# A streaming-encoder block on 8 cores: half of the FFN's halo products on VectorE, a twentieth weight slot, an earlier start of the weight stream, and a second key block in the first part

## The chip, the cores and the metric

The kernel runs on all 8 cores of one Trainium2 chip, in one launch. Every core computes 64 of the 512 tokens (and the two tokens ahead of them, its halo) and reads all weights itself; no core waits for another. The metric is the device time in microseconds of the slowest core. Weights and activations are float32 in HBM.

## The reference, cut to what matters

```python
mod = silu(c) @ w_mod + b_mod                       # 6 vectors of 2048
h = rms_norm(x, g_pre_mix) * (1 + scale_m) + shift_m
p = h @ w_in                                        # r, k, v, decay, iclr, gate, q_lat, kv_lat, k_rope
y = concat([rwkv7_mixer(p[..., :RWKV_COLS]), mla_mixer(p[..., RWKV_COLS:])])
x = x + gate_m * rms_norm(y @ w_out, g_post_mix)
h = rms_norm(x, g_pre_ffn) * (1 + scale_f) + shift_f
u = h @ w_ffn_up                                    # 2048 -> 2 * 5632
uc = conv_b + conv_w[2] * u + conv_w[1] * shift1(u) + conv_w[0] * shift2(u)
gate, val = split(uc)
x = x + gate_f * rms_norm((gelu(gate) * val) @ w_ffn_down, g_post_ffn)
```

The RWKV state runs forward over all tokens, so each core carries the whole prefix through the mixer (T = 512 columns, padded at the front), and only its own 64 tokens and the 2 halo tokens through the attention's queries, the output projection and the FFN. The depthwise convolution of width 3 is what needs `u` of the two halo tokens too.

## The kernel before, in words

**First part.** `w_mod` (96 units of 1 MB) is summed on VectorE, one unit for each output column (`sum_mod`, L798). The first 32 units give shift and scale of `h`, so the 16 blocks of `h` come one by one (`made` on ScalarE, `mask` L804 and `low_part` L808 on VectorE). Behind each block TensorE runs `first_part(n)` (L1107 for the core's own columns, L1111 for four products over all 512 tokens: decay/iclr latents, the keys and the values of head pair 0). Their weights are the pieces, one DMA for each block, in a ring of three.

**Mixer.** There are 8 head pairs. While pair p is solved (`pair`, on all engines), TensorE fills its gaps with the products of keys and values for pair p+2 (`product(f, x)`, L1134: 96 products a stage, each unit of 24 products from a weight unit of 0.5 MB that ScalarE rounds, L605, and GpSimd subtracts, L581), and VectorE sums 8 units of `w_mod`. Ahead of pair 0 stage 1 (keys and values of pair 1) is run with all that pair 0 needs: on TensorE `product(1, x)` with `decay`, `small`, `iclr`, `spread` and `rk_sum` between; on VectorE `keys(0)`, `values(0)`, `own_r`, `norm`, `normed_keys` (L859), `kept_keys` (L866), `a_tile` (L883), `k_tile` (L890), `b_tile` (L896) and `r_tile` (L900). Pair 0 begins on TensorE (L1079) when these are there. In the last pair the fill is the query latent, from 8 units `q_raw`.

**SP's queue.** SP issues nearly all DMAs, in one program order: the first part's pieces and mods, units, mods, the query units, then `w_q` (3 MB, L568) and `w_k` (L569) when all mods are summed, then in the attention `w_v` (L1510) and the stream. A transfer that has to wait for its buffer holds up all behind it on SP.

**The stream.** From the output projection on the weights are a stream of 148 units of 1 MB (`load_stream`, L1412): 16 of `w_out`, then for g in 0..10 8 units of `w_up` and 4 of `w_down` (those of group g-1 behind the up units of group g). Unit n goes to slot n mod 19: 8 slots lie over `h`, 3 over the ring of the pieces, 8 over the work area (of these, 11 to 13 over the attention's `w_q`, 14 over `w_k`, 15 over `w_v`). Unit n is issued when unit n-19 has been used.

**Attention and projection.** `stage_attention` takes the query's up-projection (L1544, waits for `w_q`), absorbs `w_k` (L1578), then scores and softmax by five tiles, with one unit of `w_out` between tiles (`project_unit`, L1427 for the own tokens and L1430 for the halo). The group norm of the RWKV result is written over `y_rwkv` (L1744).

**FFN.** For each group TensorE runs 8 up units: 4 matmuls for the own tokens (L1917) and 4 for the halo (L1923, 32 stationary columns, of which two are tokens that count), then 2 down units (L1844), the transposes of `u` (L1932, L1935) and 2 more down units. ScalarE copies `u`, starts the convolution (L2000) and takes the gelu; VectorE adds the other taps (L2072, L2099) and multiplies gate and value (L2083).

## Time and profile before

| | us |
|---|---|
| median of 3 runs | 1136.26 (1134.61 to 1161.22) |
| the profiled execution, its own time | 1135.97 |
| its span on the slowest core (5) | 1134.2 |
| spans of the other cores | 1118.0 to 1127.5 |
| TensorE busy, share of the span | 1025.1 (90%) |
| VectorE, ScalarE, GpSimd busy | 540.9, 306.2, 109.3 |
| DMA | 310.91 MB, mean 274 GB/s |

The time is that of the slowest core, and lies 1.8 us above its span. Stages of core 5, from the start of its span: first part to about 181, stage 1 to 210, eight pairs to 644, attention to 727, the rest of the output projection and the norms to 770, FFN to 1125, end. In the timelines "x8" counts records; a float32 matmul has two.

### The profile page before, as it was taken

What the parts mean: (1) busy time and instruction counts of PE and PEld (TensorE: products, weight loads), DVE (VectorE), ACT (ScalarE), POOL (GpSimd) and SP (SyncE); (2) the same over time, 40 slices, a digit from 0 to 9 for tenths busy, and PEclk for the clock granted to TensorE, in tenths of its full rate; (3) what the DMA queues carried; (4) which work ended last, traced back from release to release, by engine and by line L of the source; (5) the groups of instructions that cost most, each with busy time, mean ns of one, the idle gap of its engine ahead of it and who ended that gap; (6) DMA issues with size and microseconds to landing.
All of it is one profiled execution on the core that took longest, in us unless ns stands there. A gap on an engine that the chain in (4) does not pass through costs nothing. (4 is left out here: it accounts for less than half of the span.)

```text
span 1134.2 us, 22107 instructions; the slowest of 8 cores (1118.0 to 1134.2 us)
## 1 busy us (share of the span) xinstructions
PE 1025.1 (90%) x9854; PEld 542.9 (48%) x9854; DVE 540.9 (48%) x875; ACT 306.2 (27%) x596; POOL 109.3 (10%) x53
## 2 busy tenths in 40 slices
PE   4578779999999999899997899979999999999995
PEld 1234336777777776676774474433222222222221
DVE  6666674877878786568688461020111111111002
ACT  3311115434344434243432231111211111111102
POOL 0311102212122120111120000000000000000000
PEclk9889889999999999799999899999999999999998
DMA  9999995347465656445438799998999999999996
GB/s 286 324 323 342 345 342 186 143 178 244 171 212 194 241 184 206 163 166 199 170 135 334 234 339 365 324 354 291 315 342 344 338 340 344 335 341 345 338 341 246
DMA packets 47512, 310.91 MB, mean 274 GB/s; under 512 B 5300, under 2 KB 5300, under 8 KB 15160
## 3 DMA queue, kind: packets, MB, share of 16 engines
q1 hardware_dynamic: 46552, 306.86, 78.5%
q10 hardware_dynamic: 864, 2.62, 0.7%
q8 instruction: 78, 1.28, 0.4%
q14 instruction: 18, 0.15, 0.1%
HBM read 308.41 MB, written 1.05 MB: 273 GB/s over the span
## 5 line engine op out<-in xcount | busy, mean ns | idle before, releaser
L798 DVE CUSTOM_DVE_ANT_0 work<-work,vec 128x2048 f32<-128x2048 f32 x96 | 242.5, 2531 | 43.0 <-DMA work<-in_w_mod 42.9
L1134 PE MATMUL bank<-h_hi,w_parts 128*128 128x512 f32 x512 | 187.9, 431 | 1.8 <-DVE z L785 1.8
L2072 DVE SCALAR_TENSOR_TENSOR ff_conved<-ff_ut,vec,ff_conved 128x64 f32<-128x64 f32 x88 | 24.5, 278 | 302.6 <-ACT ff_conved L2000 302.1
L581 POOL TENSOR_TENSOR w_parts<-w_raw,w_parts 128x1024 fp32r<-128x1024 f32 x32 | 80.8, 2525 | 355.7 <-ACT w_parts L605 355.7
L1134 PEld LDWEIGHTS bank<-h_hi,w_parts 128*128 128x128 f32 x512 | 95.3, 193 | 26.1 <-issue 9.7
L1134 PE MATMUL bank<-h_lo,w_parts 128*128 128x512 f32 x256 | 107.4, 420 | 0.0
L1107 PE MATMUL bank<-piece,work 128*128 128x320 f32 x128 | 50.3, 549 | 38.8 <-DVE work L804 38.8
L1917 PE MATMUL bank<-stream_h,ff_h 128*64 128x512 f32 x328 | 79.3, 604 | 1.7 <-DMA stream_h<-in_w_up 1.6
L1984 ACT ACTIVATE ff_u<-bank 128x512 f32<-128x512 f32 x11 | 6.6, 598 | 246.6 <-PE bank L1923 246.6
L1917 PE MATMUL bank<-work,ff_h 128*64 128x512 f32 x264 | 63.8, 604 | 1.0 <-DMA work<-in_w_up 1.0
L1111 PE MATMUL bank<-work,piece 128*128 128x512 f32 x128 | 60.8, 620 | 0.0
L1107 PEld LDWEIGHTS bank<-piece,work 128*128 128x128 f32 x128 | 28.9, 236 | 62.6 <-DVE work L804 40.3
L1134 PEld LDWEIGHTS bank<-h_lo,w_parts 128*128 128x128 f32 x256 | 49.4, 193 | 11.8 <-issue 3.1
L972 DVE TENSOR_TENSOR z<-bank,con 128x512 f32<-128x512 f32 x40 | 27.7, 692 | 47.9 <-PE bank L1087 47.9
L725 ACT ACTIVATE work<-bank 128x512 f32<-128x512 f32 x40 | 23.9, 599 | 92.3 <-PE bank L1237 72.9
L1917 PEld LDWEIGHTS bank<-stream_h,ff_h 128*64 128x64 f32 x328 | 20.2, 136 | 58.1 <-issue 50.3
L1844 PE MATMUL bank<-work,ff_hid 128*64 128x512 f32 x176 | 41.1, 601 | 4.7 <-DMA work<-in_w_down 3.1
L614 ACT ACTIVATE work<-z,mod,gs 128x512 f32<-128x512 f32 x16 | 13.0, 814 | 115.4 <-DVE gs L928 111.2
L1079 PEld LDWEIGHTS bank<-z 64*64 64x64 f32 x1792 | 32.4, 142 | 24.5 <-issue 15.3
L1923 PE MATMUL bank<-stream_h,ff_h 128*32 128x512 f32 x328 | 43.7, 605 | 0.0
L1079 PE MATMUL bank<-z 64*64 64x64 f32 x1792 | 39.2, 232 | 3.2 <-ACT z L720 3.2
L1111 PEld LDWEIGHTS bank<-work,piece 128*128 128x128 f32 x128 | 26.5, 207 | 28.7 <-issue 27.0
(318 smaller groups left out, 1452.8 us busy)
## 6 DMA issues: line engine op xcount, KB each, us to landing
work<-in_w_mod SPq DMA_DIRECT2D x96, 1024.0 KB, 7.7
stream_h<-in_w_up SPq DMA_DIRECT2D x41, 1024.0 KB, 24.1
work<-in_w_up SPq DMA_DIRECT2D x33, 1024.0 KB, 19.9
work<-in_w_down SPq DMA_DIRECT2D x22, 1024.0 KB, 30.0
w_raw<-in_w_in SPq DMA_DIRECT2D x32, 512.0 KB, 6.3
stream_h<-in_w_down SPq DMA_DIRECT2D x15, 1024.0 KB, 24.9
piece<-in_pieces SPq DMA_DIRECT2D x16, 896.0 KB, 11.8
stream_ring<-in_w_up SPq DMA_DIRECT2D x14, 1024.0 KB, 24.1
```

The source lines that it names most:

```text
L581: pool.tensor_tensor(m["w_lo"][:, u % 2, :], m["w_raw"][:, u % 2, :], m["w_hi"][:, u % 2, :].bitcast(F32), ALU.subtract).then_inc(s["lo_re ...
L725: act.activation(dst, chunks(b_even), ACT.Copy).then_inc(s["tre"], 1)
L798: dve.tensor_tensor_reduce(buf[:, u % MSLOTS, :], buf[:, u % MSLOTS, :], silu[:], 1.0, vec(m, "b_mod", c), ALU.mult, ALU.add, accum_out=m[ ...
L972: dve.tensor_tensor(crossed(tq), blocks(r_step), on_all(f"m{LEVELS[l]}"), ALU.mult).then_inc(s["t"], 1)
L1079: mm = pe.matmul(out_, lhsT[HALF[h], c, :], rhs[HALF[h], c, :], start=start, stop=start or c >= NCH - 2)
L1107: pe.matmul(bank[3 + j][:, 0:OCOLS], h[:, OWN], w[:, j * OCOLS:(j + 1) * OCOLS], start=n == 0, stop=n == KD - 1)
L1111: mm = pe.matmul(b[:], w[:, at_:at_ + P], h, start=n == 0, stop=n == KD - 1)
L1134: mm = pe.matmul((b_k if j < 2 else b_v)[:], w[:, u % 2, i * P:(i + 1) * P], h[:, k_, :], start=k_ == 0 and n % 3 == 0, stop=k_ == KD - 1 ...
L1844: mm = pe.matmul(bank[c // 2][HALF[c % 2], :], lhs, unit(n)[:, cols(c)], start=first, stop=last)
L1917: pe.matmul(bank[U[g % 2]][HALF[v], :], h2[:, 2 * i + par, HALO:N], unit(n)[:, cols(2 * par + v)], start=i == 0 and par == 0, stop=i == UP ...
L1923: mm = pe.matmul(bank[UH[g % 2]][QUARTER[c], :], h2[:, 2 * i + c // 2, 0:QT], unit(n)[:, cols(c)], start=i == 0, stop=i == UPU - 1)
L2072: dve.scalar_tensor_tensor(out=conved[:, v, j % 4, :], in0=ut[:, v, j % 4, HALO - 1:N - 1], scalar=conv(n, 4 * v + 1), in1=conved[:, v, j ...
```

## The change

Four things.

1. **The first part takes the keys of pair 1 too.** The pieces are 15 x 128 columns wide in place of 14, `first_part` has a fifth product over all tokens (to bank 6; the own columns go to three banks of 512, 512 and 256 columns in place of four of 320), and the first two units of `w_in` are gone. Stage 1 keeps 48 of its 96 products (values only), and the small steps of pair 0 are interleaved more closely among them. VectorE's order at that place changes: the values of pair 0 ahead of its keys, and `keys(1)` between `k_tile(0)` and `b_tile(0)`; TensorE waits for it (`kv` 3) before pair 0.
2. **The stream over `h` starts in the last period.** The 8 units of `w_out` in the slots over `h` are issued in `stage_mix`, when the last stage's units are used and `h_own` is made, ahead of `w_q` and `w_k`.
3. **A twentieth slot.** It lies where `y_rwkv` was kept; the group norm's result goes to a tile of its own (`y_normed`), and the slot is loaded when it is there (`gn_scaled` 5).
4. **VectorE sums half of the halo products.** For groups 1 to 10 the first 4 of the 8 up units have no halo matmuls. VectorE multiplies each row of the unit with the halo token's value of that row and adds, into `acc[0]` and `acc[1]` (one for each halo token, 128 x 1024): 16 instructions a group of 1024 columns. Four matmuls with a constant (`token`) then sum `acc` over the partitions and add it to the halo's bank. The accumulators lie over constants that only the mixer reads (the constants are put in another order for it) and over a scratch tile of twice the size. A unit's slot is free when both engines are done with it (SP waits for `acc` too).

```diff
-PIECE = OWN_COLS + 4 * P
+PIECE = OWN_COLS + 5 * P
-SLOTS = H_SLOTS + RING_SLOTS + WORK_SLOTS
+SLOTS = H_SLOTS + RING_SLOTS + WORK_SLOTS + 1
...
+        m["y_normed"], at = mem.put("y_normed", [P, NPAIR, NT_OWN], F32, at)
+        last_slot, _ = mem.put("stream_last", [P, SUNIT], F32, at + 64)
...
             for j in (6, 7):
                 load_q(j)
 
+            sp.wait_ge(s["unit_used"], stage_unit(LAST_STAGE, 0))
+            sp.wait_ge(s["h_own"], 1)
+            for n in range(H_SLOTS):
+                load_stream(sp, m, d, n)
+
             sp.wait_ge(s["mod_summed"], MODS)
             sp.dma_start(wq[:], d["w_q"]).then_inc(m["loaded_q"], 16)
...
-            for x in range(6):
+            for x in range(48, 54):
                 product(1, x)
...
-            for n in range(AT_WQ):
+            for n in range(H_SLOTS, AT_WQ):
                 load_stream(sp, m, d, n)
...
             load_stream(sp, m, d, AT_WK)
+            sp.wait_ge(s["gn_scaled"], 5)
+            load_stream(sp, m, d, SLOTS - 1)
...
+        def on_vector(g):
+            return 0 if g == 0 else 4
...
+                if n - SLOTS in sums_done:
+                    sp.wait_ge(s["acc"], sums_done[n - SLOTS])
                 load_stream(sp, m, d, n)
...
+                    if i >= on_vector(g):
+                        for c in range(4):
+                            mm = pe.matmul(bank[UH[g % 2]][QUARTER[c], :], h2[:, 2 * i + c // 2, 0:QT],
+                                           unit(n)[:, cols(c)], start=i == on_vector(g), stop=g == 0 and i == UPU - 1)
                     mm.then_inc(m["used"], 1)
+                if g:
+                    pe.wait_ge(s["acc"], sums_before(g + 1))
+                for c in range(4 if g else 0):
+                    mm = pe.matmul(bank[UH[g % 2]][QUARTER[c], :], con(m, "token", HALO * QT)[:, c // 2 * QT:(c // 2 + 1) * QT],
+                                   acc[c // 2][:, cols(c % 2)], start=False, stop=True)
...
+            def halo_sums(g, units):
+
+                for i in units:
+                    n = up_unit(g, i)
+                    wait_stream(dve, m, n)
+                    for par in range(2):
+                        for t in range(HALO):
+                            before = sums_done[n] - 4 + 2 * par + t
+                            w, column = unit(n)[:, 2 * par * T:2 * (par + 1) * T], h2[:, 2 * i + par, t:t + 1]
+                            if i == 0 and par == 0:
+                                if g > 1:
+                                    dve.wait_ge(s["acc_used"], g - 1)
+                                dve.tensor_scalar(acc[t], w, column, None, ALU.mult).then_inc(s["acc"], 1)
+                            else:
+                                dve.wait_ge(s["acc"], before - 1)
+                                dve.scalar_tensor_tensor(out=acc[t], in0=w, scalar=column, in1=acc[t],
+                                                         op0=ALU.mult, op1=ALU.add).then_inc(s["acc"], 1)
+
             for g in range(FGROUPS):
+                if g + 1 < FGROUPS:
+                    halo_sums(g + 1, range(2))
...
+                if g + 1 < FGROUPS:
+                    halo_sums(g + 1, range(2, 4))
```

SP's queue at the end of the mixer, before: the last query units, `w_q` and `w_k`, and the stream only behind the stage's end.

```order
L507 DMA work<-in_w_mod 128x2048 x3
L493 DMA q_raw<-in_w_in 128x1024 x2
L568 DMA work<-in_w_q 128x6144
L569 DMA work<-in_w_k 128x2048
L340 UNCONDITIONAL_BRANCH
L1506 UNCONDITIONAL_BRANCH
L1508 DMA z<-in_late 2x512
L1509 DMA work<-in_early 2x528
L1510 DMA work<-in_w_v 128x2048
L1412 DMA stream_h<-in_w_out 128x2048 x8
```

The same place now:

```order
L516 DMA work<-in_w_mod 128x2048 x3
L502 DMA q_raw<-in_w_in 128x1024 x2
L1426 DMA stream_h<-in_w_out 128x2048 x8
L580 DMA work<-in_w_q 128x6144
L581 DMA work<-in_w_k 128x2048
L348 UNCONDITIONAL_BRANCH
L1520 UNCONDITIONAL_BRANCH
L1522 DMA z<-in_late 2x512
L1523 DMA work<-in_early 2x528
L1524 DMA work<-in_w_v 128x2048
```

Eight transfers of 1 MB have moved from behind `w_v` to ahead of `w_q`.

VectorE ahead of pair 0, before (L859 is `normed_keys`, L866 `kept_keys`, L883 `a_tile`, L890 `k_tile`, L896 `b_tile`, L900 `r_tile`, the two pairs L783/L785 at the end `keys(1)` and `values(1)`):

```order
L859 SCALAR_TENSOR_TENSOR z<-z,vec,bank 128x512
L866 TENSOR_TENSOR z<-z 128x512
L871 SCALAR_TENSOR_TENSOR work<-work,vec,z 128x66
L876 SCALAR_TENSOR_TENSOR z<-z 128x512
L883 SCALAR_TENSOR_TENSOR z<-z 128x512
L890 TENSOR_TENSOR z<-z 128x512
L896 SCALAR_TENSOR_TENSOR z<-z 128x512
L900 TENSOR_TENSOR work<-work 128x66
L904 TENSOR_TENSOR work<-bank,work 128x66
L783 TENSOR_SCALAR z<-bank,omm 128x512
L785 SCALAR_TENSOR_TENSOR z<-bank,vec,z 128x511
```

Now, with the same steps under their new line numbers:

```order
L870 SCALAR_TENSOR_TENSOR z<-z,vec,bank 128x512
L877 TENSOR_TENSOR z<-z 128x512
L882 SCALAR_TENSOR_TENSOR work<-work,vec,z 128x66
L887 SCALAR_TENSOR_TENSOR z<-z 128x512
L894 SCALAR_TENSOR_TENSOR z<-z 128x512
L901 TENSOR_TENSOR z<-z 128x512
L794 TENSOR_SCALAR z<-bank,omm 128x512
L796 SCALAR_TENSOR_TENSOR z<-bank,vec,z 128x511
L907 SCALAR_TENSOR_TENSOR z<-z 128x512
L911 TENSOR_TENSOR work<-work 128x66
L915 TENSOR_TENSOR work<-bank,work 128x66
```

`keys(1)` has moved from behind the last step that pair 0 waits for to ahead of `b_tile`.

In the FFN, where nothing stood on VectorE between the product of gate and value of one group (L2083) and the first tap of the next (L2072), now sixteen instructions stand: eight for units 2 and 3 of the next group, then eight for units 0 and 1 of the group after it.

## Rows read from the trace of the kernel before

**Rows 1.** Span and granted clock of the slowest core.

```profile
core 5: 1134.2 us, clock 0.959
```

**Rows 2.** Windows of core 5: stretch, busy by engine, granted clock, DMA share, GB/s.

```profile
800.00:900.00 100.00, 100.00 (x554) 27.56 (x556) 11.64 (x52) 15.15 (x41) 0.00 (x0) 1.00 0.99 337
1110.00:1120.00 10.00, 8.27 (x43) 3.03 (x43) 3.74 (x17) 3.75 (x11) 0.00 (x0) 1.00 1.01 424
```

**Rows 3.** The chain that ended last, its end: start, us, what.

```profile
1092.70 30.39 DMA work<-in_w_down
1123.14 1.96 PE bank L1844 x8
```

**Rows 4.** The same chain where the FFN begins, and two down steps a group apart.

```profile
769.86 1.87 PE bank L1917 x8
771.73 1.00 PE bank L1923 x8
...
818.33 3.58 PE bank L1844 x16
...
849.63 3.58 PE bank L1844 x16
```

**Rows 5.** Window at the FFN's first units, columns as in rows 2.

```profile
770.00:774.00 4.00, 4.00 (x23) 0.93 (x20) 0.48 (x3) 1.55 (x6) 0.00 (x0) 1.00 0.26 47
```

**Rows 6.** VectorE's timeline, the end of group 0's convolution.

```profile
800.76 0.43 DVE L2083 TENSOR_TENSOR ff_hid<-ff_conved 128x256 f32<-128x256 f32 x1 [0.77 <-ACT ff_conved L2003]
```

**Rows 7.** SP's timeline at the end of the mixer.

```profile
624.25 0.90 SPq L493 DMA_DIRECT2D q_raw<-in_w_in  x2
638.72 0.33 SPq L568 DMA_DIRECT2D work<-in_w_q  x1
...
647.91 5.43 SPq L1412 DMA_DIRECT2D stream_h<-in_w_out  x8
```

**Rows 8.** DMA issues with KB each and median us from issue to landing.

```profile
work<-in_w_q SPq DMA_DIRECT2D x1, 3072.0 KB, 12.1
...
work<-in_w_k SPq DMA_DIRECT2D x1, 1024.0 KB, 15.9
work<-in_w_v SPq DMA_DIRECT2D x1, 1024.0 KB, 11.0
```

**Rows 9.** Windows around the start of the attention, columns as in rows 2.

```profile
632.00:636.00 4.00, 4.00 (x27) 1.58 (x26) 4.00 (x4) 1.22 (x6) 0.00 (x0) 1.00 0.14 57
...
648.00:652.00 4.00, 4.00 (x11) 2.59 (x11) 1.45 (x5) 2.29 (x4) 0.00 (x0) 0.50 0.91 291
```

**Rows 10.** TensorE's timeline, the query's up-projection.

```profile
655.00 7.36 PE L1544 MATMUL bank<-z,work 128*128 128x66 f32 x64
```

**Rows 11.** The first part: a window (columns as in rows 2), VectorE, TensorE.

```profile
100.00:130.00 30.00, 24.33 (x59) 12.45 (x58) 19.84 (x24) 5.34 (x8) 4.38 (x4) 0.89 1.00 345
...
169.77 2.35 DVE L798 CUSTOM_DVE_ANT_0 work<-work,vec 128x2048 f32<-128x2048 f32 x1
...
171.56 3.60 PE L1111 MATMUL bank<-work,piece 128*128 128x512 f32 x8
```

**Rows 12.** TensorE ahead of pair 0: last 24 products of stage 1, then pair 0.

```profile
204.31 0.48 PE L1134 MATMUL bank<-h_hi,w_parts 128*128 128x512 f32 x1
...
209.76 0.40 PE L1134 MATMUL bank<-h_hi,w_parts 128*128 128x512 f32 x1
210.09 1.16 PE L1079 MATMUL bank<-z 64*64 64x64 f32 x64
```

**Rows 13.** VectorE and GpSimd ahead of pair 0.

```profile
201.12 2.57 DVE L866 TENSOR_TENSOR z<-z 128x512 f32<-128x512 f32 x1
...
204.53 0.68 DVE L883 SCALAR_TENSOR_TENSOR z<-z 128x512 f32<-128x512 f32 x1
...
205.74 2.89 DVE L896 SCALAR_TENSOR_TENSOR z<-z 128x512 f32<-128x512 f32 x1
...
200.74 2.40 POOL L581 TENSOR_TENSOR w_parts<-w_raw,w_parts 128x1024 fp32r<-128x1024 f32 x1 [7.16 <-ACT w_parts L605]
```

More of the change, by code:

```diff
@@ L462, in stage_unit @@
         def stage_unit(f, j):
-            return 4 * (f - 1) + j
+            return 4 * (f - 1) + j - 2
         def piece_slot(n):
@@ L539, in _ @@
                     sp.dma_start(d["tables"], tables[:]).then_inc(s["kept"], 16)
-            for j in range(2):
+            for j in range(2, 4):
                 load_unit(stage_unit(1, j))
@@ L543, in _ @@
                 load_low(q)
-            for j in range(2, 4):
-                load_unit(stage_unit(1, j))
             for u in range(2 * KD, 2 * KD + MSLOTS):
@@ L693, in _ @@
             rounded(KD - 1)
-            round_unit(stage_unit(1, 0))
+            round_unit(stage_unit(1, 2))
             act.wait_ge(s["block_used"], KD)
-            for n in range(4):
-                act.activation(own[:, n * OCOLS:(n + 1) * OCOLS], bank[3 + n][:, 0:OCOLS], ACT.Copy).then_inc(s["own"], 1)
-            round_unit(stage_unit(1, 1))
+            for n, of in enumerate(OCOLS):
+                act.activation(own[:, of], bank[3 + n][:, 0:of.stop - of.start], ACT.Copy).then_inc(s["own"], 1)
+            round_unit(stage_unit(1, 3))
             act.wait_ge(s["lat"], 1)
@@ L710, in _ @@
             exponents(0)
-            for f, j in ((1, 3), (2, 0), (2, 1)):
-                round_unit(stage_unit(f, j))
+            for j in range(2):
+                round_unit(stage_unit(2, j))
             def pair(p):
@@ L955, in _ @@
             k_tile(0)
+            keys(1)
             b_tile(0)
@@ L958, in _ @@
             own_bonus(0)
-            keys(1)
             values(1)
@@ L1105, in first_part @@
                 w, h = m["piece"][slot], tmp[:, n % 4, :]
-                for j in range(4):
-                    pe.matmul(bank[3 + j][:, 0:OCOLS], h[:, OWN], w[:, j * OCOLS:(j + 1) * OCOLS], start=n == 0,
+                for j, of in enumerate(OCOLS):
+                    pe.matmul(bank[3 + j][:, 0:of.stop - of.start], h[:, OWN], w[:, of], start=n == 0,
                               stop=n == KD - 1)
-                for j, b in enumerate((b_odd, b_even, b_k, b_v)):
+                for j, b in enumerate((b_odd, b_even, b_k, b_v, bank[6])):
                     at_ = OWN_COLS + j * P
@@ L1193, in _ @@
             mm.then_inc(s["gd_turned"], 1)
-            for x in range(6, 24):
+            for x in range(54, 58):
                 product(1, x)
@@ L1198, in _ @@
             decay(0)
-            for x in range(24, 36):
+            for x in range(58, 64):
                 product(1, x)
@@ L1823, in up_unit, with sums_before @@
             return KD + g * UPU + max(g - 1, 0) * DNU + i
+        def on_vector(g):
+            return 0 if g == 0 else 4
+        def sums_before(g):
+            return sum(4 * on_vector(e) for e in range(g))
+        sums_done = {up_unit(g, i): sums_before(g) + 4 * (i + 1) for g in range(FGROUPS) for i in range(on_vector(g))}
         def down_unit(g, i):
@@ L1916, in _ @@
                         for v in range(2):
-                            pe.matmul(bank[U[g % 2]][HALF[v], :], h2[:, 2 * i + par, HALO:N],
-                                      unit(n)[:, cols(2 * par + v)], start=i == 0 and par == 0,
+                            mm = pe.matmul(bank[U[g % 2]][HALF[v], :], h2[:, 2 * i + par, HALO:N],
+                                           unit(n)[:, cols(2 * par + v)], start=i == 0 and par == 0,
                                       stop=i == UPU - 1 and par == 1)
@@ L2132 @@
     pieces = np.concatenate([w[:, :1024], w[:, lo[2]:lo[3]], w[:, lo[0]:lo[1]], rope_lo, w[:, lo[1]:lo[2]], rope_hi,
[L2133 removed]
+                             w[:, 1024:1024 + P], w[:, 2048:2048 + P], w[:, 1024 + P:1024 + 2 * P]], 1).reshape(KD, P, PIECE)
     parts = []
     for p in range(1, NPAIR):
[L2136 removed]
+        parts += [w[:, g * 1024 + p * P:g * 1024 + (p + 1) * P] for g in range(1 if p > 1 else 2, 3)]
     parts += [w[:, lo[4]:lo[5]]]
```

71 lines of the change are left out of this document (39 added, 32 removed).

## The prediction, as it went on record

> **What bounds the kernel now.** Read in this order: the cores, the busy shares by stage, the chain that ended last, then the waits of the stage that this chain comes from.
>
> The slowest core is core 5 [rows 1]. In the FFN TensorE is busy throughout and so is the DMA: from 800 to 900 us both stand at their full share, at 337 GB/s [rows 2]. Two engines at 100% do not tell which one ends the kernel; the chain does. Its end is a transfer of `w_down`, behind which TensorE has 1.96 us left [rows 3]. So the last group waits for the DMA, and what TensorE saves in the FFN is taken off a side that has room at the end.
>
> The rate of the DMA is fixed, so what sets its end is when it could begin. At 770 us its share falls to 0.26 [rows 5]: all 19 slots are full, and the next unit can be issued only when the FFN's first up unit has been used, at 771.73 + 1.00 = 772.7 [rows 4]. Units 0 to 34 are in by then. The other 113 of the 148 land by 1123.1 [rows 3], so 350.4/113 = 3.10 us a unit. **The end is the start of the FFN plus the units that are then still missing times 3.1 us.** TensorE needs less: an up unit takes 1.87 + 1.00 = 2.87 us (the own and the halo matmuls, start to start), two down units 3.58, a group of 12 units 849.63 - 818.33 = 31.3 [rows 4], against 37.2 for the DMA. I read the four parts of the change against this sentence.
>
> **The change part by part.**
>
> *Halo sums.* TensorE loses 4 x 1.00 us a group and gets one set of four matmuls back, 1.0: 28.4 us a group in place of 31.3, some 29 us over ten groups. All of it lies on the side that has room: the DMA still needs 37.2. Worth 0; TensorE only begins to wait for transfers earlier (it works off 20 units at 2.37 us each against 3.10, so it has caught up some 200 us into the FFN). VectorE gets 16 instructions of 1024 columns a group. No row shows one; an instruction with 512 columns and two inputs in SBUF takes 0.68 us [rows 13], one pass over 2048 columns 2.35 [rows 11], so between 1.17 (half of the latter) and 1.36 (twice the former). I take 1.2, since of the 0.68 a part is paid once an instruction: 19 us a group, beside some 4 for the convolution (VectorE is busy 11.64 of 100 us in rows 2). That is 23 of 37 us: it fits.
>
> What it does cost is slots, at one place. `halo_sums(1, 2..3)` stand behind the convolution of group 0, so the slots of up units 2 and 3 of group 1 come free not when TensorE is done with them (from 795.4 on 1.87 us a unit, so at 801 and 803) but at 806 and 811: the convolution of group 0 ends at 801.2 [rows 6], then 4.8 us a unit. SP issues in order, and just then the DMA has nothing in store. It stands idle for some 4 us there, against 1 before: +2.5 (0 to +5).
>
> *Twentieth slot.* At the FFN's start 36 units are in, 112 missing: -3.1. The other end is 0, if the queue were still loading the 36th when the FFN begins.
>
> *Stream over h in the last period.* The idle DMA at 632 to 636 us (share 0.14, [rows 9]) is filled. But its end is not set by how early the slots over `h` are full. What the move sets is the place of `w_q` in the queue. The last query units are issued at 624.25, `w_q` at 638.72, and the stream units only at 647.91 [rows 7]; `w_q` took 12.1 us [rows 8] and landed at 650.8. TensorE starts on it at 655.00 without a wait [rows 10]: 4.2 us of slack. Now 8 MB go ahead of it. The queue is free of mods and query units at about 632, 8 x 3.1 = 24.8 us take it to 656.8, and `w_q` (3 MB) needs 9.3 more and some 0.5 to land: 666.6 to 667. TensorE waits 12 us at L1544, and everything behind it to the FFN's start moves by as much; TensorE has hardly a gap between 650 and 755. That the queue keeps its order: `w_k`, issued right behind `w_q`, landed 4 us after it (15.9 in place of 12.1), and `w_v` 11.0 us after its issue just ahead of the stream, while eight stream units stood behind them [rows 7, 8]; units that took a share would have held both up by more.
>
> The Trainium skill says in "DMA: Bandwidth & Descriptors", section "Queues, rings and completion order", that each engine takes descriptors in ring order, but that completion is not first in, first out. By the first half the wait is the 12 us above; by the second alone `w_q` could land as early as before, and the sum would lose the wait and the clock term below: 1135. The three landings of rows 8 agree with the first half.
>
> After a wait the clock is lower: behind the short gap at the start of the attention it was granted at 0.50 (the 1.2 GHz level) in the window from 648 to 652 [rows 9]. With the same 5 us behind a wait of 12, half of these go to work that needs twice the time: +2.5 (0 to +5).
>
> *Second keys in the first part.* The blocks of the first part come at the pace of the DMA: its share is 1.00 at 345 GB/s, TensorE's 24.33 of 30 us [rows 11]. The wider pieces add 64 KB each, 1.05 MB over 16, at 345 GB/s 3.0 us. The last two blocks run on TensorE back to back, and each gets a fifth product of 3.60/4 = 0.9 us [rows 11]: 1.8. So the first part ends 4.8 us later. In return stage 1 has 48 products less. A product takes (209.76 - 204.31)/23 = 0.237 us [rows 12], so TensorE needs 11.4 us less. But VectorE's chain ends as late: `b_tile` at 208.63 [rows 13], pair 0 at 210.09 [rows 12]. This chain gets shorter only where it waits for TensorE: `small(0)` stands behind 16 products in place of 36, -4.7. `keys(1)` comes into it, two passes over 512 columns of some 0.7 us: +1.5 (0.68 for one in rows 13). Two of its instructions took 2.57 and 2.89 us where others of their size took 0.68, both while GpSimd worked (200.74 to 203.14 for the first) [rows 13]; with the new order I expect one or two such meetings, so 0 to -2. Chain: -3.2 to -5.2; with the first part's +4.8 the net is between -0.4 and +1.6, and wider by what a stage that is laid anew can do, -4 to +3. I take 0.
>
> The Trainium skill, "SBUF — State Buffer", section "Who interferes with whom", has it that a VectorE instruction with two inputs in SBUF waits out a whole GpSimd instruction, which rows 13 show (2.57 us beside 2.40). By this rule each meeting costs 2 us; if the new order leaves two of them the sum stands at 1149, if it leaves none at 1147 or a little below it.
>
> **Sum**, against the profiled execution: 1135.97 + 12 (wait for `w_q`) + 2.5 (clock) - 3.1 (slot) + 2.5 (slots held by VectorE) + 0 (front) + 0 (TensorE in the FFN) = 1149.9; I say 1149. The profiled execution and the median of the runs (1136.26) differ by 0.3.
>
> **The rivals.**
>
> *A, forecast: `w_q` behind the stream, 1149.* Its own range is 1141 to 1157 (12 ± 2, and the bounds of the small terms).
>
> *B, the queue decides, so the earlier start is a gain: 1126, not slower than before.* If the slots did not matter and only bytes in the queue did, the idle time filled at 632 to 640 (7 us) and at 770 (3 us) would come off the end, whatever TensorE waits for. For it: a DMA share of 1.00 over hundreds of microseconds [rows 2], and 424 GB/s when other cores had ended, so one core's idle time speeds up the others. Against: the 0.26 at 770 [rows 5], which shows the slots full already with 19, and 12 us later they are full all the more. The point from which it decides: the DMA has no idle slice between 700 us and the FFN's first unit.
>
> *C, no wait: 1135.* `w_q` lands in time, and slot and held slots cancel.
>
> *D, the FFN's pace falls on an engine: 1165 and above.* Waiting for the DMA 23% of the time, TensorE may get the lower clock; an up unit at half the clock costs 4.7 us against 3.1. With a third of the last 50 units so, and not made good, that is 17 x 1.6 = 27 us, on top of A less some overlap. For it: the 0.50 of rows 9 after idle time. Against: between 1110 and 1120 us TensorE was busy 83% at clock 1.00 [rows 2], and once it falls behind it has no more idle time. The same price if each of VectorE's instructions took over 2 us.
>
> *E, the front pays: 1142.* All of TensorE's 11.4 us count, less 4.8. Against: the chain of rows 13.
>
> **How the numbers follow.** A 0.60, B 0.11, C 0.09, D 0.12, E 0.08. The range is 1131 to 1164: it leaves out a part of B and of D. A measurement of this kernel tells about 2% (23 us) from no change: faster needs under 1113.5, slower over 1159. Faster 0.03 (a large B); slower: D and the upper edge of A, 0.17; within 2%: 0.80.
>
> **What would show it.** Right: TensorE waits some 12 us for `w_q` at its first L1544 matmul (L1560 in the new file) on every core; the DMA share falls below one half in some slices between 700 us and the FFN, and once more some 30 us into the FFN; the FFN's first up unit is used 12 to 16 us later than 772.7, and last landing minus that time is 345 to 352 us; pair 0 starts within 3 us of 210.09; 16 VectorE instructions a group of 1.17 to 1.36 us. Wrong: no wait at L1544 (C); a wait, but a DMA without idle time and an earlier end (B); a clock under 0.9 for long stretches after 950 us (D); pair 0 at 203 or earlier (E).

## The result, and the profile after

The changed kernel takes 1158.46 us (median of 4 runs, 1157.67 to 1160.29), the kernel before 1135.43 (median of 4). The ratio is 1.0212, with a 95% interval of 1.0189 to 1.0235: slower by some 24 us. The forecast was 1149. In some executions of any of the kernels the cores of one die have a lower granted clock and take longer (1161.22 us for one of the four before); ratios and intervals leave these out, medians do not.

Spans of three of the cores after, with the granted clock; in the profile of before they were 1120.0, 1134.2 [rows 1] and 1121.1 us:

```profile
core 0: 1143.2 us, clock 0.961
...
core 5: 1154.3 us, clock 0.961
...
core 7: 1156.2 us, clock 0.951
```

All eight cores are later. The slowest core of one execution is partly chance: core 5 was slowest before because its eight pairs took 16 us longer than any other core's, with a lower granted clock between 400 and 600 us. So the stretches below are means over the eight cores, from the start of the first matmul of each kind in their profiles ("first part" is the last matmul of its last block, "pair 7" the last start of the triangular products L1091 in the last pair, "attention" the first start of L1553, "QN" the first matmul of the query's up-projection L1560, the one that waits for `w_q`, "QN last" the last matmul of that group). One profiled execution stands behind each row.

```
us, mean of 8 cores  first part  to pair 0  to pair 7  to attention  to QN  to QN last  to FFN  to end   span
before                    180.2       29.9      393.2          37.1    1.0         7.1   106.6   369.5  1124.7
after                     186.6       26.8      394.0          38.5   13.8        13.5   108.7   368.8  1150.6
```

Of the 25.9 us, 12.8 are the wait for `w_q`, 6.4 the first QN group, 2.1 what follows it, 3.3 stand at pair 0, 2.2 between pair 0 and the attention, and -0.7 in the FFN (rounded each).

**The wait for `w_q`.** Waits of TensorE on core 5 from 205 to 790 us (engine, line, who ended it: us, times, longest):

```profile
PE bank L1560 <- DMA work<-in_w_q: 12.5, 1, 12.5
PE bank L1091 <- DVE work L911: 4.4, 1, 4.4
```

SP's issues on the same core:

```profile
618.22 4.64 SPq L1426 DMA_DIRECT2D stream_h<-in_w_out  x8
633.26 0.33 SPq L580 DMA_DIRECT2D work<-in_w_q  x1
```

and the time of this transfer from issue to landing, where it was 12.1 us before [rows 8]:

```profile
work<-in_w_q SPq DMA_DIRECT2D x1, 3072.0 KB, 29.5
```

It is issued 15 us behind the eight units and lands at 633.26 + 29.5 = 662.8. The transfer kept its turn behind them: `w_k`, issued behind it, took 32.3. The first half of the rule that the prediction took from the Trainium skill, "DMA: Bandwidth & Descriptors", section "Queues, rings and completion order" (descriptors are taken in ring order), agrees with that; the early landing that the prediction worked out from its second half alone did not come.

Behind the wait the stream meets full slots, since TensorE uses them later. Two windows of core 5 (columns as in rows 2), in which the kernel before had a DMA share of 0.98 and 0.85:

```profile
710.00:720.00 10.00, 10.00 (x51) 4.07 (x51) 2.32 (x6) 1.74 (x5) 0.00 (x0) 1.00 0.43 149
720.00:730.00 10.00, 10.00 (x72) 5.56 (x70) 0.63 (x2) 2.05 (x6) 0.00 (x0) 1.00 0.45 158
```

**The clock behind the wait.** TensorE on core 5 (start, us, engine, line, what), and its windows (columns as in rows 2):

```profile
649.27 1.07 PE L1553 MATMUL bank<-z,con 64*64 64x512 f32 x2
662.79 13.92 PE L1560 MATMUL bank<-z,work 128*128 128x66 f32 x64 [12.46 <-DMA work<-in_w_q]
676.51 2.07 PE L1565 MATMUL bank<-z,con 128*128 128x264 f32 x4
678.51 4.09 PE L1571 MATMUL bank<-z,work 128*64 128x66 f32 x64
```

```profile
660.00:670.00 10.00, 7.21 (x34) 7.21 (x34) 0.00 (x0) 0.07 (x1) 0.00 (x0) 0.50 0.97 333
670.00:680.00 10.00, 10.00 (x59) 9.12 (x59) 0.87 (x1) 1.67 (x4) 0.00 (x0) 0.56 0.56 220
680.00:690.00 10.00, 9.52 (x92) 8.09 (x91) 7.72 (x10) 4.61 (x9) 0.00 (x0) 1.00 0.51 160
```

The same 64 matmuls took 7.36 us before [rows 10]. The granted clock stands at 0.50 (the 1.2 GHz level) through the whole group and through the next one (2.07 us against 1.11), 16 us of work; only the third, at 4.09 against 3.95, is at its old pace.

**Pair 0.** The last first-part block starts 6.4 us later, pair 0 3.3 us. VectorE's and GpSimd's rows on core 5 ahead of it (start, us):

```profile
208.27 2.89 DVE L894 SCALAR_TENSOR_TENSOR z<-z 128x512 f32<-128x512 f32 x1
211.09 0.68 DVE L901 TENSOR_TENSOR z<-z 128x512 f32<-128x512 f32 x1
...
213.32 1.70 DVE L907 SCALAR_TENSOR_TENSOR z<-z 128x512 f32<-128x512 f32 x1
214.95 0.21 DVE L911 TENSOR_TENSOR work<-work 128x66 f32<-128x66 f32 x1
```

```profile
208.06 2.55 POOL L593 TENSOR_TENSOR w_parts<-w_raw,w_parts 128x1024 fp32r<-128x1024 f32 x1 [14.66 <-ACT w_parts L617]
212.13 2.35 POOL L593 TENSOR_TENSOR w_parts<-w_raw,w_parts 128x1024 fp32r<-128x1024 f32 x1 [1.52 <-ACT w_parts L617]
```

and the windows of that core, ahead of pair 0 and behind it:

```profile
210.00:215.00 5.00, 0.90 (x4) 0.38 (x3) 4.86 (x6) 1.78 (x2) 2.96 (x2) 0.96 0.30 107
215.00:220.00 5.00, 4.69 (x83) 3.48 (x84) 4.23 (x12) 0.18 (x1) 0.00 (x0) 0.50 0.34 108
```

TensorE is now idle for the last 4.4 us ahead of pair 0, where in the kernel before it had products up to 209.76 [rows 12], and starts pair 0 at 0.50. The wait is 4.4 us on all eight cores. Two VectorE instructions still meet GpSimd: 2.89 and 1.70 us for what takes 0.69 alone. The first ends at 211.16, 0.55 us behind the GpSimd instruction beside it (210.61), the second at 215.02, 0.54 behind the next one (214.48).

**The FFN.** VectorE's sums for one unit, core 5:

```profile
857.96 0.75 DVE L2120 TENSOR_SCALAR con<-stream_ring,ff_h 128x1024 f32<-128x1024 f32 x1 [5.77 <-PE bank L1961]
858.63 0.75 DVE L2120 TENSOR_SCALAR ff_acc_late<-stream_ring,ff_h 128x1024 f32<-128x1024 f32 x1
859.29 1.28 DVE L2123 SCALAR_TENSOR_TENSOR con<-stream_ring,ff_h,con 128x1024 f32<-128x1024 f32 x1
860.48 1.28 DVE L2123 SCALAR_TENSOR_TENSOR ff_acc_late<-stream_ring,ff_h,ff_acc_late 128x1024 f32<-128x1024 f32 x1
```

The next one starts 1.20 us after the one before it. TensorE has turned into the engine that waits, and keeps its clock all the same (core 5):

```profile
900.00:1000.00 100.00, 87.59 (x456) 25.77 (x452) 64.75 (x100) 15.13 (x39) 0.00 (x0) 1.00 1.00 340
1000.00:1100.00 100.00, 80.67 (x414) 22.71 (x412) 53.75 (x77) 14.71 (x38) 0.00 (x0) 1.00 1.00 340
```

The end of the chain on core 5, which ends as in rows 3 with a transfer of `w_down`:

```profile
1111.89 31.35 DMA stream_h<-in_w_down
1143.23 0.04 issue
1143.28 1.96 PE bank L1875 x8
```

### The profile page after: what moved, and what is told of

Same layout as the page of the kernel before. It is cut to its first block and busy times, and to the rows that moved or that the text cites. A ratio compares the mean times of both kernels' runs of the same rounds, so it can differ in the third digit from the quotient of the medians.

```text
span 1156.2 us, 21758 instructions; the slowest of 8 cores (1143.2 to 1156.2 us)
## 1 busy us (share of the span) xinstructions
PE 1005.8 (87%) x9566; PEld 536.9 (46%) x9566; DVE 719.4 (62%) x1035; ACT 305.9 (26%) x593; POOL 107.3 (9%) x51
## 5 line engine op out<-in xcount | busy, mean ns | idle before, releaser
L1146 PE MATMUL bank<-h_hi,w_parts 128*128 128x512 f32 x480 | 175.4, 429 | 4.4 <-DVE work L796 3.3
L1146 PEld LDWEIGHTS bank<-h_hi,w_parts 128*128 128x128 f32 x480 | 88.3, 191 | 29.1 <-issue 14.3
L1146 PE MATMUL bank<-h_lo,w_parts 128*128 128x512 f32 x240 | 101.1, 421 | 0.0
L1948 PE MATMUL bank<-work,ff_h 128*64 128x512 f32 x320 | 77.3, 613 | 14.8 <-DMA work<-in_w_up 14.7
L1119 PE MATMUL bank<-piece,work 128*128 128x512 f32 (+1 forms) x96 | 47.7, 642 | 35.3 <-DVE work L815 35.3
L1948 PE MATMUL bank<-stream_h,ff_h 128*64 128x512 f32 x288 | 69.5, 614 | 9.0 <-DMA stream_h<-in_w_up 9.0
L1123 PE MATMUL bank<-work,piece 128*128 128x512 f32 x160 | 72.9, 603 | 0.0
L1948 PEld LDWEIGHTS bank<-work,ff_h 128*64 128x64 f32 x320 | 20.9, 138 | 68.8 <-issue 41.8
L1119 PEld LDWEIGHTS bank<-piece,work 128*128 128x128 f32 x96 | 20.5, 227 | 68.0 <-DVE work L815 37.0
L1091 PE MATMUL bank<-z 64*64 64x64 f32 x1792 | 39.6, 232 | 7.8 <-DVE work L911 4.4
L1091 PEld LDWEIGHTS bank<-z 64*64 64x64 f32 x1792 | 32.7, 142 | 29.1 <-issue 18.3
L1875 PE MATMUL bank<-stream_h,ff_hid 128*64 128x512 f32 x160 | 37.9, 602 | 5.9 <-DMA stream_h<-in_w_down 5.2
```

The lines of the kernel that those rows point to most:

```text
L1091: mm = pe.matmul(out_, lhsT[HALF[h], c, :], rhs[HALF[h], c, :], start=start, stop=start or c >= NCH - 2)
L1119: pe.matmul(bank[3 + j][:, 0:of.stop - of.start], h[:, OWN], w[:, of], start=n == 0, stop=n == KD - 1)
L1123: mm = pe.matmul(b[:], w[:, at_:at_ + P], h, start=n == 0, stop=n == KD - 1)
L1146: mm = pe.matmul((b_k if j < 2 else b_v)[:], w[:, u % 2, i * P:(i + 1) * P], h[:, k_, :], start=k_ == 0 and n % 3 == 0, stop=k_ == KD - 1 ...
L1875: mm = pe.matmul(bank[c // 2][HALF[c % 2], :], lhs, unit(n)[:, cols(c)], start=first, stop=last)
L1948: mm = pe.matmul(bank[U[g % 2]][HALF[v], :], h2[:, 2 * i + par, HALO:N], unit(n)[:, cols(2 * par + v)], start=i == 0 and par == 0, stop=i ...
```

## The experiments

Each kernel ran against the kernel before on the same chip; the ratio is given with its 95% interval. The intervals are several us wide, and the runs of the kernel before on the second chip spread most. So the argument goes by the stretches, whose table stands behind the runs. Rows are quoted where a reading rests on them.

**One thing moved: `w_q` ahead of the eight loads.**

```diff
-            sp.wait_ge(s["unit_used"], stage_unit(LAST_STAGE, 0))
-            sp.wait_ge(s["h_own"], 1)
-            for n in range(H_SLOTS):
-                load_stream(sp, m, d, n)
             sp.wait_ge(s["mod_summed"], MODS)
             sp.dma_start(wq[:], d["w_q"]).then_inc(m["loaded_q"], 16)
             sp.dma_start(wk[:], d["w_k"]).then_inc(m["loaded_k"], 16)
+            sp.wait_ge(s["unit_used"], stage_unit(LAST_STAGE, 0))
+            sp.wait_ge(s["h_own"], 1)
+            for n in range(H_SLOTS):
+                load_stream(sp, m, d, n)
```

> The changed kernel with one thing moved: the eight stream loads over h stand behind w_q and w_k instead of ahead of them. Theory (the place of w_q in the queue costs the wait and the low clock behind it): the first QN matmul waits 0 us, its group of matmuls takes 7.4 us and not 13.9, the FFN's first up unit starts 21 us earlier on every core, and the whole comes to 1136 to 1139 us, ratio to the kernel before 1.000 to 1.004. Rival (the halo sums on VectorE or the new front cost the time, and the wait for w_q is only slack eaten): 1150 or more, ratio over 1.012. Rival (loads that start later cost as much as the wait saves): 1145 to 1158.

Measured: 1.0133 (1.0094 to 1.0172). The wait is gone and the QN group takes 7.1 us, as the theory had it; yet the whole came to 1148.25 us, which the theory excluded and the range of the second rival (1145 to 1158) takes in. The same eight loads cost at two other places. TensorE's waits on core 5, and SP's issues:

```profile
PE bank L1544 <- ACT z L1650: 7.5, 1, 7.5
...
PE bank L1603 <- DMA work<-in_early: 1.2, 1, 1.2
```

```profile
633.79 9.19 SPq L1425 DMA_DIRECT2D stream_h<-in_w_out  x8
644.97 0.32 SPq L1521 DMA_DIRECT2D z<-in_late  x1
```

SP needs 9.19 us to issue the eight, and the stage ends for all engines only when SP has: the attention's first ScalarE instruction waited 9.2 us there, against 5.2 before. And the small loads of the masks now stand behind 8 MB (a wait of 1.2 us on core 5, 3.7 on core 0). From pair 7 to the attention it is 42.4 us against 38.5, and from the last QN matmul to the FFN 112.6 against 108.7. This stretch has parts that I did not follow.

**The stream over `h` as before, all else changed.** The first eight loads go back behind `w_v`.

```diff
-            for n in range(H_SLOTS, AT_WQ):
+            for n in range(AT_WQ):
                 load_stream(sp, m, d, n)
```

> The changed kernel with the stream over h back at its old place, behind the loads of the masks and w_v that open the attention; front, halo sums and slot 20 stay. Theory (of the 13 us that e1_wq_first kept, 5 us were SP's issuing of eight loads ahead of the barrier between the stages and the mask loads behind 8 MB of stream made 6 us more): the mean over the cores of last pair to attention is back at 37 to 38.5 us, from the last QN matmul to the FFN at 106.5 to 107.5 us; FFN start 21 us earlier than in the changed kernel, the whole 1135 to 1140 us, ratio 1.000 to 1.005. Rival (the rest is the new front and the sums): 1145 or more, ratio over 1.009.

Measured: 0.9998 (0.9948 to 1.0048). The FFN starts at 759.1 us as a mean, 22.8 earlier than after the whole change. So undoing this part alone takes the loss away but for some 3 us (spans of 1127.4 us as a mean against 1124.7); both stretches of the last experiment are back (38.9 and 107.4).

**The stream over `h` alone, on the kernel before.** The same edit in the other direction.

> The kernel before with only the eight stream loads over h put ahead of w_q. Theory: this part alone makes the wait of 12.5 us and 8 us of low clock behind it; the DMA's early start gives nothing back, as the slots are full before the FFN: 1153 to 1158 us, ratio 1.016 to 1.020. Rival (much of the loss belongs to the other parts): 1140 to 1148. Rival (only bytes in the queue count): 1126 to 1135.

Measured: 1.0230 (1.0188 to 1.0272), a little above the expected band. From attention to QN 14.9 us, the group 13.5. This part alone makes as much as all four.

**All halo products back on TensorE, the rest changed.** `halo_sums` and its accumulators are left out, and SP's waits for them.

> The changed kernel with all halo products back on TensorE; slot 20, the stream ahead of w_q and the front stay. Theory (the slots that VectorE holds some 30 us into the FFN cost 3 us, TensorE's saved matmuls are hidden behind the DMA): 1154 to 1157 us, the FFN 2 to 4 us shorter from its first up unit to the end. Rival (TensorE's time in the FFN counts): 1165 or more, the FFN 10 us or more longer. Rival (held slots cost nothing): 1158 to 1160.

Measured: 1.0221 (1.0183 to 1.0258). The FFN is 369.7 us against 368.8, not 2 to 4 shorter; nor did it get 10 us longer. This run alone would say, with the second rival, that held slots cost nothing.

**The four sums of group 1 ahead of group 0's convolution.**

```diff
                 if g + 1 < FGROUPS:
-                    halo_sums(g + 1, range(2))
+                    halo_sums(g + 1, range(2 if g else 4))
...
-                if g + 1 < FGROUPS:
+                if g and g + 1 < FGROUPS:
                     halo_sums(g + 1, range(2, 4))
```

> The changed kernel with all four halo sums of group 1 ahead of the convolution of group 0, so that VectorE frees the slots of group 1 early; later groups as before. Theory (held slots cost 3 us of DMA time): the DMA share between 800 and 820 us rises from 0.82 to over 0.93 on core 0, the FFN is 2 to 4 us shorter than 368.7 us (mean of the cores), the whole 1154 to 1157 us. Rival (the idle time is made good later or was there without VectorE, as e3_no_sums hints with 369.7 us): the FFN stays within 1 us.

Measured: 1.0143 (1.0067 to 1.0219), 1156.81 us, FFN 363.9 us, 4.9 less than in the changed kernel where 2 to 4 were expected. The window from 800 to 820 us of core 0 (the 0.82 that the expectation gives to core 5 is this core's), first of the changed kernel, then of this one:

```profile
800.00:820.00 20.00, 20.00 (x102) 5.48 (x105) 13.31 (x25) 5.13 (x12) 0.00 (x0) 0.91 0.82 252
```

```profile
800.00:820.00 20.00, 18.80 (x106) 6.01 (x106) 3.98 (x18) 6.23 (x14) 0.00 (x0) 1.00 0.99 331
```

The idle time of the DMA between 15 and 45 us into the FFN (length times one less the share, mean of the cores) is 3.8 us in the changed kernel, 1.1 without the sums, 0.75 here, and 2.0 before. So the held slots are real and cost 2.7 to 3.0 us of DMA time. The two kernels that lack this idle time, without the sums and with early sums, still differ by 5.8 us in the FFN. Some 4 of these are the rate: bytes over busy time, from the FFN's first matmul to the last landing, gives 338.5 GB/s without the sums and 342.3 here, and 338.5 to 343 over all fourteen profiles. At 350 us that is up to 5 us, more than any of the small terms in the FFN. So the idle time is measured, and what it adds to the whole is not, beyond that.

**The front of the kernel before, the rest changed.** Narrow pieces, both units of keys of pair 1 in stage 1, VectorE's old order.

> The changed kernel with the front of the kernel before (pieces of 14 blocks, both keys units in stage 1, the old order of VectorE); stream over h, sums and slot stay. Theory (the new front costs 3 us at pair 0 and nothing further on): pair 0 starts at 210 to 211 us as a mean over the cores against 213.3, the whole is 2 to 4 us below the changed kernel, 1154 to 1157 us. Rival (the front costs nothing, pair 0 varies from run to run): 213 us. Rival (the front gives time): over 1160.

Measured: 1158.58 us, 1.0161 (1.0092 to 1.0230); by the ratio that is 6 us less than the changed kernel, by the median nothing, so the stretches have to tell. Pair 0 is at 211.3 us, and the 4.4 us wait is gone. Over all profiles, the six with the new front against the eight with the old: last block of the first part 186.6 against 181.5 us, from there to pair 0 26.6 against 30.1, so pair 0 1.6 us later; from pair 0 to pair 7 394.1 against 391.9, another 2.2, which the low clock behind the wait can explain (6 us of it, 3 us at most), and it lies in pair 0: from its start to that of pair 1 it is 54.5 to 55.8 us with the new front against 52.1 to 52.9; and from pair 7 to the attention 38.4 to 38.9 us against 36.3 to 37.4 (leaving out `w_q` first and the two kernels with matmuls ahead of the barrier), another 1.8 whose cause I did not find (it lies in the last pair, where VectorE ends its last sum of `w_mod` 1 to 3 us later). In all some 5.5 us.

**TensorE kept busy in the wait.** Results nobody reads, in a bank that the QN group overwrites.

```diff
+            for n in range(16):
+                pe.matmul(bank[4][:], con(m, "ones"), con(m, "below", T), start=True, stop=True)
             pe.wait_ge(m["loaded_q"], 16)
```

> The changed kernel with 16 matmuls of 128x512 on constants, whose results nobody reads, put on TensorE in front of the wait for w_q (9.5 us at 0.592 us each); nothing else differs. Theory (the 6.6 us by which the first QN group is longer, and some 2 us behind it, are the clock that fell while TensorE was idle): the wait shrinks to 0 to 4 us, the group takes 7.4 to 9 us, the FFN starts 5 to 8 us earlier, the whole is 1150 to 1154 us. Rival (the group is slow because w_q's last part is still landing or because the DMA takes SBUF's time): the group takes 13 to 14 us as before and the whole stays at 1157 to 1160.

Measured: 1156.72 us, 1.0188 (1.0155 to 1.0221), 3 us above the expected band. Core 5:

```profile
648.90 14.00 PE L1556 MATMUL bank<-con 128*128 128x512 f32 x32
662.74 7.26 PE L1562 MATMUL bank<-z,work 128*128 128x66 f32 x64
669.83 1.11 PE L1567 MATMUL bank<-z,con 128*128 128x264 f32 x4
```

```profile
660.00:670.00 10.00, 10.00 (x72) 8.40 (x71) 0.00 (x0) 0.39 (x1) 0.00 (x0) 1.00 0.97 342
```

The group starts at the same moment as in the changed kernel (662.79), with `w_q` just landed and the DMA at its full share, and takes 7.26 us. So what the 13.92 had above that was the clock, and neither the landing nor the DMA beside it. One mistake in the expectation: 0.592 us is one record, and each matmul has two; the sixteen took 14.0 us, 0.88 each, so the filling was 1.4 us longer than the wait (mean of the cores). Attention to FFN came down from 136.0 to 130.3 us, and as means the group takes 7.7 us and the way from it to the FFN 107.4 (13.5 and 108.7 in the changed kernel, 7.1 and 106.6 before).

**Slot 20 alone, on the kernel before.**

> The kernel before with the twentieth slot and the moved group-norm result alone. Theory (one unit less is missing when the FFN starts): FFN start to end 1 to 3 us shorter than the 369.6 us of the kernel before (mean of the cores), the whole 1131 to 1136 us, ratio 0.996 to 1.001. Rival (the slot is worth nothing): no difference in that stretch beyond 0.5 us.

Measured: 0.9924 (0.9869 to 0.9978), below the expected band. The FFN is 366.1 us against 369.5, and the DMA's idle time in the first 15 us of it 1.1 against 4.0. That is the size of the term (3.1), and the rate does not blur it here: it is 341.5 GB/s in both profiles.

**Two of the eight loads ahead of `w_q`, with slot 20.**

> The kernel before with slot 20 and only two of the eight stream loads over h ahead of w_q. Theory (the loss comes with the bytes that stand ahead of w_q, not with early loads as such): 2 MB ahead are 6.2 us, of which TensorE's slack of 4.2 us and the DMA's idle time in front of w_q hide all or all but 2 us: wait for w_q 0 to 2 us, nothing gained at the end since the slots are full in any case, ratio within 0.003 of e9_slot_alone. Rival (w_q is held up by any early stream unit through the shared queue): wait of 4 us or more. Rival (an earlier start pays): 5 us below e9_slot_alone.

Measured: 0.9963 (0.9944 to 0.9983), 0.004 above slot 20 alone, which ran on another chip. No wait for `w_q`, and nothing gained: the slots are full earlier, and the DMA is idle for 4.1 us in the first 15 us of the FFN, where slot 20 had left 1.1. The idle time was not filled but moved. The FFN is 3.4 us longer than with slot 20 alone, of which some 2.5 are the rate (339.0 GB/s against 341.5). The windows from 755 to 770 us of core 5, first here, then with slot 20 alone:

```profile
755.00:770.00 15.00, 15.00 (x90) 3.42 (x84) 0.00 (x0) 0.00 (x0) 0.00 (x0) 1.00 0.92 316
```

```profile
755.00:770.00 15.00, 15.00 (x84) 3.41 (x84) 0.54 (x3) 1.40 (x5) 0.00 (x0) 1.00 1.01 346
```

**Slot 20 with the halo sums, those of group 1 early; old front and old stream.**

> The kernel before with slot 20 and the halo sums on VectorE, those of group 1 all ahead of the first convolution; old front, stream at its old place. Theory (TensorE's saved matmuls are hidden behind the DMA in the FFN): FFN start to end within 2 us of the 366.1 of e9_slot_alone (mean of the cores), DMA idle 15 to 45 us into the FFN about 1 us, ratio 0.990 to 0.998. Rival (TensorE's saved time counts, as 363.9 us in e6_sums_early hints): FFN 363 us or less, ratio under 0.990.

Measured: 0.9957 (0.9932 to 0.9981). The FFN takes 368.2 us, 2.1 more than with slot 20 alone, with 0.2 us of idle DMA between 15 and 45 us. TensorE's saved 29 us do not show.

**Busy matmuls in two gaps.** Slot 20, with five matmuls at the end of the mix stage, and five and one ahead of the FFN's transposes.

```diff
+            for n in range(5):
+                pe.matmul(bank[TURNED][:], con(m, "ones"), con(m, "ident", T), start=True, stop=True)
             pe.wait_ge(s["sq2"], 3)
             over_tokens("2", 2, True)
+            for n in range(1):
+                pe.matmul(bank[TURNED][:], con(m, "ones"), con(m, "ident", T), start=True, stop=True)
             pe.wait_ge(s["diag"], 2)
```

> The kernel before with the twentieth slot, and matmuls of 128x512 whose results nobody reads in TensorE's idle time at two places: five at the end of the mix stage, in front of the barrier, five and one in front of the transposes that open the FFN. Theory (after an idle time TensorE works at the 1.2 GHz level, and that costs here about 4 us at the start of the attention and 5 us at the start of the FFN): from the last pair to the last matmul ahead of the QN group 33 us in place of 36.6, from the last QN matmul to the FFN 103 to 105 in place of 107.5, whole 7 to 9 us below e9_slot_alone, ratio to the kernel before 0.985 to 0.990. Rival (these stretches are paced by ScalarE and VectorE, or the clock falls all the same): no stretch changes by more than 1 us, ratio as e9_slot_alone.

Measured: 0.9956 (0.9938 to 0.9974), less than expected. Core 0, the mix stage's end, and the FFN's transposes:

```profile
624.56 6.15 PE L1397 MATMUL bank<-con 128*128 128x512 f32 x10
633.54 1.11 PE L1537 MATMUL bank<-z,con 128*128 128x66 f32 x8 [2.83 <-ACT z L1643]
```

```profile
749.53 2.05 PE L1899 MATMUL bank<-ff_diag,ff_x 128*128 128x128 f32 x16
```

The clock part is as expected: the eight 128x66 matmuls take 1.11 us against 1.97 with slot 20 alone, and the sixteen transposes 2.05 against 3.78. But the five matmuls take 6.15 us there, with a granted clock of 0.67 from 625 to 630 us, twice what one record of 0.592 us for each would give, and stand ahead of the barrier that all engines wait for: the stretch to the attention grew from 36.6 to 40.4 us. At the FFN it shrank from 107.5 to 105.9. Two or three matmuls in place of five were not tried.

**Both together.**

> e11_slot_sums_early with the idle-time matmuls of e10_slot_busy_gaps. Theory: the two gains add, 7 to 9 us below e11_slot_sums_early, the fastest of all kernels here, ratio 0.983 to 0.990. Rival (with the FFN starting earlier the DMA has a unit more missing, so that only half of the gain at the FFN's start is left): 3 to 5 us below e11_slot_sums_early.

Measured: 0.9951 (0.9918 to 0.9985), 1129.67 us, 0.9 below the same kernel without the busy matmuls, where the theory had 7 to 9 and the rival 3 to 5. The gains do not add.

Five kernels are faster than the kernel before by 0.4 to 0.8%, and all have slot 20; among them no order can be told. The stretches of all of them, in us, means of eight cores:

```
                     first part  to pair 0  to pair 7  to attention  to QN  to QN last  to FFN  to end   span
w_q first                 187.6       26.6      395.3          42.4    1.0         7.1   112.6   368.7  1141.2
stream as before          184.8       26.5      393.4          38.9    1.0         7.1   107.4   368.3  1127.4
stream over h alone       182.2       29.9      392.6          37.4   14.9        13.5   108.8   371.2  1150.5
no sums on VectorE        186.5       26.1      393.0          38.4   14.3        13.5   109.3   369.7  1150.8
sums early                186.6       26.7      393.9          38.9   13.9        13.5   108.6   363.9  1146.1
old front                 181.4       29.9      391.5          36.9   15.0        13.5   108.8   366.9  1143.9
busy in the wait          187.5       26.6      394.7          38.5   15.2         7.7   107.4   369.4  1147.0
slot 20 alone             181.2       29.9      391.9          36.6    1.0         7.1   107.5   366.1  1121.3
two ahead, slot 20        181.8       29.9      391.6          36.6    1.0         7.1   106.9   369.5  1124.4
slot 20, sums early       182.4       30.8      392.4          36.3    1.0         7.1   107.1   368.2  1125.4
slot 20, busy gaps        181.6       30.1      391.3          40.4    1.0         7.1   105.9   366.7  1124.0
slot 20, both             181.4       30.5      390.4          39.6    1.0         7.1   106.3   365.1  1121.4
```

## Why the prediction was right and wrong, by its own steps

**What bounds the kernel (start of the FFN plus missing units times 3.1 us): held, but the 3.1 us is not fixed.** The FFN took 369.5 us before and 368.8 after, so all of the loss lies ahead of it. On core 5 the last landing is 354.9 us behind the end of the FFN's first up unit (1143.23 less 787.30 + 1.06), where the prediction had 345 to 352. The excess over one unit less than before is half idle DMA time (8.3 us from there to the last landing, 4.2 before) and half the rate (340 GB/s against 343).

**`w_q` behind the stream, 12 us: held.** 12.8 us as a mean, 10.9 to 14.9 on the cores. Undone alone, all but some 3 us of the loss is gone; done alone, all of it is there. Rivals B and C fall with it, B also by its own sign: the DMA share falls to 0.43 and 0.45 between 710 and 730 us.

**The lower clock behind the wait, +2.5 (0 to 5): the step that was mis-sized.** It is 6.4 us in the QN group and 1.3 to 2.1 behind it (108.7 against 107.4 with the wait filled and 106.6 before), some 8 in all. The window of rows 9 shows 0.50 behind a short gap, and I took its length, 5 us, as the length that any gap leaves behind. Behind this wait the 1.2 GHz level stayed for 16 us of work on core 5, and filling the wait with matmuls took nearly all of it away. The two ends of the range came from one row and from zero; the whole group at half the clock (7.36 us), which stood in rows 10, would have been a much better term, and still a little short.

**Front, 0 (-4 to +3): the terms held, the step left two consequences out.** Over all profiles the first part got 5.1 us longer (4.8 expected) and the chain from there to pair 0 3.5 shorter (3.2 to 5.2 expected): +1.6, the upper end of what these terms gave; I took 0. In the changed kernel itself it is +3.3, and on core 5 pair 0 starts at 215.31, 5.2 us behind 210.09, where the prediction's sign was 3 us. What was missing is that TensorE, with 48 products less, runs out of work 4.4 us before VectorE's chain ends and begins pair 0 at 0.50, which by its size and its place, pair 0, accounts for the 2.2 us up to pair 7 (no run kept TensorE busy there). The last 1.8, between pair 7 and the attention, stay open. Rival E falls.

The prediction also took from the Trainium skill, "SBUF — State Buffer", section "Who interferes with whom", that a VectorE instruction with two inputs in SBUF waits out a whole GpSimd instruction. The rows on pair 0 agree for both meetings, which end 0.55 and 0.54 us behind the GpSimd instruction, as in rows 13 (203.69 against 203.14). But what a meeting costs is the rest of that instruction and not the whole: 2.2 us for the one that began 0.2 us into it, 1.0 for the one that began 1.2 us into it, where the prediction had 2 us for each. Two meetings are left, the case for which it had kept its sum. That these 3.2 us make up most of TensorE's wait of 4.4 was not tried.

**Slot 20, -3.1: held; slots held by VectorE, +2.5: held as idle time.** 3.4 us less in the FFN with the slot alone; 2.7 to 3.0 us of idle DMA from the held slots, which the spread of the rate hides in the whole. **VectorE's sums:** 1.20 us apart, as taken (the first two of a group 0.75); **TensorE's saving worth 0:** with slot 20 and the sums on the old front the FFN takes 368.2 us against 366.1, so no part of the 29 us shows, within the 5 us that the rate can hide. **Rival D:** it falls, as the clock is 1.00 from 1000 to 1100 us though TensorE is idle for 19% of it (D reckoned with 23%).

In sum: the mean over the cores rose by 25.9 us where the sum had 14. Of the 12 between them, 5 to 6 are the clock, 5.5 the front with what follows it, 0.8 the wait. The slowest core rose by less, 22 us in the profiles and 23 by the medians, so the forecast for it was low by 9; the interval of the ratio, 1.0189 to 1.0235, spans the 2% that the prediction took as the line between no change and slower. That the forecast came as near as this is partly luck: the sum starts from core 5, whose pairs had lost 16 us in that one execution. For the same reason its first up unit is used 15.6 us later than before (788.36 against 772.7), inside the 12 to 16 of the prediction, while the mean over the cores is 26.8. The 1141 to 1157 that rival A names as its own do not follow from its terms, whose bounds add up to 1139 to 1163; the measured 1158.46 lies above the first and inside the second.

## What to carry to other kernels

A transfer that is issued "early" is early only for itself: price it by what stands behind it in its queue, and by the barrier that waits for the engine issuing it. Moving the same eight loads cost at `w_q`, then at the barrier and the masks, and where they cost nothing they gained nothing either, as the slots were full in any case. And price a new wait of TensorE as the wait plus the work behind it at half the clock; take for that work at least the whole first group (here 7.36 us, where the clock cost some 8), not the length of some other low-clock stretch.

## What the runs showed of the hardware that was not expected

- Behind a wait of 12.5 us the granted clock stayed at 0.50 through 13.9 us of matmuls and the 2.07 us behind them; with matmuls in the wait it was 1.00. From 1000 to 1100 us of the changed kernel, where TensorE was busy for 80.67 us and waited in between, it was 1.00.
- On core 5, SP took 4.64 us to issue eight loads of 1 MB in the changed kernel, and 9.19 with `w_q` and `w_k` just ahead of them.
- The rate of the DMA in the FFN, bytes over busy time, differed between kernels that load the same weights by 1.4% (338.5 to 343 GB/s, means of eight cores), which is 5 us of this kernel's time.
- On core 5, ahead of pair 0, four VectorE instructions with both inputs in SBUF (two before the change, two after) ran beside a GpSimd instruction, and all ended 0.54 to 0.56 us behind it, whether they had begun 0.2 or 1.2 us into it. One that read a PSUM bank took 0.75 us there, as without GpSimd.
